# Attention's weighted sums as half-row pairs in two PSUM banks, side work in lumps of two matmuls, head norms twelve steps behind

## The diff under test

Units and buffers stay; the inside of a step, the order on TensorE and the evacuation differ.

- A latent unit's 18 steps are two halves of nine; a step takes 4 key tiles for 128 queries instead of 2 for 256. Scores are eight 64-row matmuls of 128 columns, weighted sums sixteen 64-row matmuls of 129 columns: rows 0 to 63 of a key tile go to one bank of pO, rows 64 to 127 to the other. A prompt unit has two steps instead of one (Exp over half as much), so there are 1184 steps instead of 1168.
- VectorE takes the sums out twice per unit: a copy of the first bank, then an add of the second. The next half's first sums wait for both.
- Side work stands between scores and weighted sums, two matmuls of a gate or two convolution parts at a time, at steps 0, 1, 3, 4, 6 and 7 of a half's nine (0 to 7 in the first half of every second unit).
- Scaling by the head norm comes 12 steps after the unit's end instead of 5, the transpose at least 14 instead of 8.

```diff
--- before.py
+++ after.py
@@ -651,12 +651,18 @@
         n += 18
         if i % 4 == 3:
             p = i // 4
-            out.append((1, p % 4, TS + (p // 4) * TP, 1, p, n))
-            n += 1
+            out.append((1, p % 4, TS + (p // 4) * TP, 2, p, n))
+            n += 2
     return out
 
 
-NSTEP = 64 * 18 + 16
+NSTEP = 64 * 18 + 16 * 2
+
+
+def p2_part(u, s):
+
+    kind, _, _, ns, _, _ = p2_units()[u]
+    return s // (ns // 2), s % (ns // 2), 2 if kind else 4
 
 
 def p2_owner():
@@ -664,12 +670,21 @@
     return [(u, s) for u, (_, _, _, ns, _, _) in enumerate(p2_units()) for s in range(ns)]
 
 
-SIDE_PARTS = {"stat": (1, 0.95), "gate": (8, 0.216), "conv": (8, 0.30), "outT": (1, 0.20), "row": (2, 0.9), "col": (2, 1.3), "ckT": (2, 0.25)}
+SIDE_PARTS = {"stat": 1, "gate": 4, "conv": 4, "outT": 1, "row": 2, "col": 2, "ckT": 2}
+LAG = 12
+
+
+def p2_lumps():
+
+    out = []
+    for u, (_, _, _, ns, _, n0) in enumerate(p2_units()):
+        for sub in range(2):
+            f, half = n0 + sub * (ns // 2), ns // 2
+            out += [f] if half == 1 else range(f, f + 8) if u % 2 == 0 and sub == 0 else [f, f + 1, f + 3, f + 4, f + 6, f + 7]
+    return [n for n in out if n >= 12]
 
 
 def p2_side():
-
-
 
     work = []
     mod = [("row", 0), ("row", 1), ("col", 2), ("col", 3), ("col", 4), ("col", 5), ("row", 6), ("row", 7)]
@@ -684,35 +699,24 @@
             if (4 * g + q) % 3 == 0 and 0 <= x < 8:
                 work.append((mod[x][0], mod[x][1], 0))
     work.append(("stat", NG - 1, 0))
-    total = sum(SIDE_PARTS[w[0]][0] * SIDE_PARTS[w[0]][1] for w in work)
-    rate = total / (NSTEP - 60)
-    ends = {n + ns - 1 + 8: u for u, (_, _, _, ns, _, n) in enumerate(p2_units())}
-    out, owed, pending = [], 0.0, []
-    cur = None
+    ends = {n + ns - 1 + LAG + 2: u for u, (_, _, _, ns, _, n) in enumerate(p2_units())}
+    lumps = set(p2_lumps())
+    out, pending, cur = [], [], None
     for n in range(NSTEP + 16):
-        owed += rate
         if n in ends:
             pending.append(ends[n])
-        while True:
+        if n in lumps and (work or cur is not None):
             if cur is None:
-                if pending:
-                    out.append(("outT", pending.pop(0), 0, [n]))
-                    continue
-                if not work or n < 12:
-                    break
                 kind, a, b = work.pop(0)
                 cur = [kind, a, b, []]
-            if owed <= 0:
-                break
-            parts, cost = SIDE_PARTS[cur[0]]
             cur[3].append(n)
-            owed -= cost
-            if len(cur[3]) == parts:
+            if len(cur[3]) == SIDE_PARTS[cur[0]]:
                 out.append(tuple(cur))
                 cur = None
-        if n < 12:
-            owed = 0.0
-    assert cur is None and not work and not pending
+        if cur is None and (n in lumps or n >= NSTEP - 20):
+            while pending:
+                out.append(("outT", pending.pop(0), 0, [n]))
+    assert cur is None and not work and not pending, (cur, len(work), pending)
     return out
 
 
@@ -1066,14 +1070,15 @@
             if kind == 1 and h == 0:
                 j = (q0 - TS) // TP
                 T.wait_ge(k.ld_kvp[j % 2], 48 * (j // 2 + 1))
-        if n == 16:
+        if n == 8:
             T.wait_ge(k.ckT_evac, 2)
         if n >= 2:
             T.wait_ge(k.exp_done, n - 1)
-        for t in range(2):
+        sub, ss, nt = p2_part(u, s)
+        for t in range(nt):
             for a in range(2):
-                last = T.matmul(b.pS[n % 2][:, a, t * QB:(t + 1) * QB], lhsT=keys(u, 2 * s + t)[a * 64:(a + 1) * 64, :],
-                                rhs=b.qTt[u % 4][a * 64:(a + 1) * 64, :], start=True, stop=True)
+                last = T.matmul(b.pS[n % 2][:, a, t * 128:(t + 1) * 128], lhsT=keys(u, nt * ss + t)[a * 64:(a + 1) * 64, :],
+                                rhs=b.qTt[u % 4][a * 64:(a + 1) * 64, sub * 128:(sub + 1) * 128], start=True, stop=True)
         last.then_inc(k.s_mm, 1)
 
     def weighted(n):
@@ -1085,17 +1090,16 @@
             T.wait_ge(k.vones, 5)
             T.wait_ge(k.ld_cv, 16 * NCT)
         T.wait_ge(k.exp_done, n + 1)
-        for a in range(2):
-            if s == 0 and u >= 1:
-                T.wait_ge(k.o_evac, 2 * (u - 1) + a + 1)
-            for t in range(2):
-                for qc in range(2):
-                    last = T.matmul(b.pO[:, a, qc * VW:qc * VW + 129],
-                                    lhsT=b.PT[n % 4][:, a * 512 + t * QB + qc * 128:a * 512 + t * QB + (qc + 1) * 128],
-                                    rhs=values(u, 2 * s + t), start=(s == 0 and t == 0 and qc == 0),
-                                    stop=(s == ns - 1 and t == 1), skip_group_check=True)
-            if a == 0 and s == ns - 1:
-                last.then_inc(k.av_half, 1)
+        sub, ss, nt = p2_part(u, s)
+        if ss == 0 and 2 * u + sub >= 1:
+            T.wait_ge(k.o_evac, 2 * (2 * u + sub))
+        for t in range(nt):
+            for a in range(2):
+                for r in range(2):
+                    last = T.matmul(b.pO[:, r, a * VW:a * VW + 129],
+                                    lhsT=b.PT[n % 4][64 * r:64 * r + 64, a * 512 + t * 128:a * 512 + (t + 1) * 128],
+                                    rhs=values(u, nt * ss + t)[64 * r:64 * r + 64, :], start=(ss == 0 and t == 0 and a == 0),
+                                    stop=(ss == ns // 2 - 1 and t == nt - 1), skip_group_check=True)
         last.then_inc(k.av_mm, 1)
 
     def side_part(m, p):
@@ -1109,7 +1113,8 @@
                 T.wait_ge(k.ld_h[g % 2], 16 * (g // 2 + 1))
             if p == 0 and g == 0 and j % 4 == 0:
                 T.wait_ge(k.ld_w[j // 4], 32)
-            last = T.matmul(px[:], lhsT=b.wg[:, p, j * 128:(j + 1) * 128], rhs=b.hTw[g % 2][:, p, :], start=(p == 0), stop=(p == 7))
+            for kk in range(2 * p, 2 * p + 2):
+                last = T.matmul(px[:], lhsT=b.wg[:, kk, j * 128:(j + 1) * 128], rhs=b.hTw[g % 2][:, kk, :], start=(kk == 0), stop=(kk == 7))
         elif kind == "conv":
             x = 4 * g + j
             if p == 0:
@@ -1117,11 +1122,12 @@
             if x == 0 and p == 0:
                 T.wait_ge(k.wc_done, 2)
             segs = p2_conv_segments(g)
-            for o0, w0, nt, t0 in segs:
-                for jj in range(4):
-                    last = T.matmul(px[32 * jj:32 * jj + 32, o0:o0 + nt], lhsT=b.Wc[:, p, 4 * j + jj, :],
-                                    rhs=b.xc[x % 2][:, jj, w0 + 4 * p:w0 + 4 * p + nt], start=(p == 0 and o0 == 0), stop=(p == 7),
-                                    tile_position=(0, 32 * jj), skip_group_check=True)
+            for q in range(2 * p, 2 * p + 2):
+                for o0, w0, nt, t0 in segs:
+                    for jj in range(4):
+                        last = T.matmul(px[32 * jj:32 * jj + 32, o0:o0 + nt], lhsT=b.Wc[:, q, 4 * j + jj, :],
+                                        rhs=b.xc[x % 2][:, jj, w0 + 4 * q:w0 + 4 * q + nt], start=(q == 0 and o0 == 0), stop=(q == 7),
+                                        tile_position=(0, 32 * jj), skip_group_check=True)
         elif kind == "outT":
             T.wait_ge(k.onb_done, g + 1)
             pv = px[:].bitcast(BF16)
@@ -1162,14 +1168,14 @@
     for n in range(NSTEP + 16):
         if n + 2 < NSTEP:
             scores(n + 2)
-        if n < NSTEP:
-            weighted(n)
         for m in range(len(side)):
             for p in range(len(side[m][3])):
                 if side[m][3][p] == n:
                     if m < 2 and p == 0:
                         T.wait_ge(k.ckT_evac, m + 1)
                     side_part(m, p)
+        if n < NSTEP:
+            weighted(n)
     phase_end(T, k, 2)
 
 
@@ -1184,11 +1190,17 @@
 
 def p2_scalar(nc, k):
     S, b = nc.scalar, k.p2
+    units, owner = p2_units(), p2_owner()
     for n in range(NSTEP):
         S.wait_ge(k.s_mm, n + 1)
         if n >= 4:
             S.wait_ge(k.av_mm, n - 3)
-        S.activation(out=b.PT[n % 4][:], in_=b.pS[n % 2][:].rearrange("p a q -> p (a q)"), func=AF.Exp, scale=0.125).then_inc(k.exp_done, 1)
+        u, st = owner[n]
+        if units[u][0] == 0:
+            S.activation(out=b.PT[n % 4][:], in_=b.pS[n % 2][:].rearrange("p a q -> p (a q)"), func=AF.Exp, scale=0.125).then_inc(k.exp_done, 1)
+        else:
+            S.activation(out=b.PT[n % 4][:].rearrange("p (a q) -> p a q", a=2)[:, :, 0:256], in_=b.pS[n % 2][:, :, 0:256],
+                         func=AF.Exp, scale=0.125).then_inc(k.exp_done, 1)
     phase_end(S, k, 2)
 
 
@@ -1199,20 +1211,22 @@
     convs = [m for m, w in enumerate(side) if w[0] == "conv"]
     outs = [m for m, w in enumerate(side) if w[0] == "outT"]
 
-    def take(u):
-        oc = b.ocp[u % 2]
-        if u >= 2:
+    def take(u, sub):
+        oc, v = b.ocp[u % 2], 2 * u + sub
+        kind, h, q0, ns, i, n0 = units[u]
+        if u >= 2 and sub == 0:
             V.wait_ge(k.o_step, 6 * (u - 2) + 3)
```

(24 more changed lines are left out.)

## What the kernel has to compute

```python
def diff_attention(q, k, v, lam):
    ...
        s1 = jnp.einsum('bqhd,bkhd->bhqk', qblk[..., :QK_DIM], k1).astype(jnp.float32) * scale
        s2 = jnp.einsum('bqhd,bkhd->bhqk', qblk[..., QK_DIM:], k2).astype(jnp.float32) * scale
        a = jax.nn.softmax(s1, axis=-1) - lam * jax.nn.softmax(s2, axis=-1)
        return jnp.einsum('bhqk,bkhv->bqhv', a.astype(v.dtype), v)
...
    o = diff_attention(q, keys, vals, lam)
    o = rmsnorm(o, lp['w_head_norm']) * (1.0 - lam_init)
    attn_out = o.reshape(B, T, ATTN_W) @ lp['w_attn_proj']
    glu = u[..., :CONV_CH] * jax.nn.sigmoid(u[..., CONV_CH:])
    cv = jax.nn.silu(layernorm(dwconv(glu, lp['w_conv_dw']), lp['conv_ln_g'], lp['conv_ln_b']))
    conv_out = cv @ lp['w_conv_proj']
    merged = jax.nn.sigmoid(g[..., :D_MODEL]) * attn_out + jax.nn.sigmoid(g[..., D_MODEL:]) * conv_out
```

## Where the time went without the edit

| | us |
|---|---|
| median of 3 runs (3717.21 to 4148.44) | 3719.01 |
| the profiled execution | 3722.43 |
| its span on the slowest core (core 7) | 3720.9 |
| spans of the 8 cores | 3685.4 to 3720.9 |
| TensorE matmul busy | 3448.0 (93%) |
| ScalarE busy | 2213.2 (59%), of it Exp of the scores 1187.8 in 1168 instructions |
| VectorE busy | 1728.8 (46%) |
| weighted sums (line 1093), first and last matmul | 503.3 and 2098.6 |
| 1100 to 1200 us: weighted matmuls, 8 to a step | 606 |
| the same stretch: Exps, their busy time | 76, 77.3 |
| mean granted TensorE clock, core 7 | 0.959 |

### Its profile

How to read it: one execution, slowest core, us unless ns; L and a number is a source line. 1 busy time by engine, 2 the same in 40 slices (tenths; PEclk the granted TensorE clock), 3 DMA queues, 4 the chain that set the end, 5 groups by cost and what they waited for, 6 DMA issues and landing times.

```text
span 3720.9 us, 77552 instructions; the slowest of 8 cores (3685.4 to 3720.9 us)
## 1 busy us (share of the span) xinstructions
PE 3448.0 (93%) x27032; PEld 1796.2 (48%) x27032; DVE 1728.8 (46%) x2990; ACT 2213.2 (59%) x3108; POOL 1081.2 (29%) x1174
## 2 busy tenths in 40 slices
PE   7999959999999999899999699929999999998898
PEld 6555435555545555455555344414444444444443
DVE  1555214443344343223333256516766667665665
ACT  1766547777777777677777655225555555553553
POOL 0000012313123131321321266613333333333233
PEclk9999979999999999999999799959999999999899
DMA  8545493454434343833310389751111211111111
GB/s 190 149 140 156 148 183 63 98 96 107 66 88 97 83 114 70 112 70 69 69 58 26 113 283 305 248 169 40 43 66 58 68 41 42 66 52 47 36 57 40
DMA packets 305939, 374.61 MB, mean 101 GB/s; under 512 B 91886, under 2 KB 241226, under 8 KB 304730
## 3 DMA queue, kind: packets, MB, share of 16 engines
q1 hardware_dynamic: 241066, 320.31, 28.6%
q0 software_dynamic: 64496, 49.33, 10.0%
HBM read 287.03 MB, written 133.91 MB: 113 GB/s over the span
## 4 chain that ended last, share of the span: by engine, by line
PE 67%; POOL 8%; issue 7%; ACT 6%; DMA 6%; DVE 4%; SPq 1%; POOLq 0%; ACTq 0%; DVEq 0%
PE pO L1093 16%; PE pS L1075 9%; PE pD L1722 9%; PE pX L1112 7%; POOL actT L1680 6%; PE pM L55 3%; PE pa L55 3%; PE pb L55 3%; PE pX L1122 3%; ACT ta L1814 3%; ACT ta L1793 3%; PE pq L55 2%; PE pk L55 2%; PE pv L55 2%; PE pB L55 2%
## 5 line engine op out<-in xcount | busy, mean ns | idle before, releaser
L1191 ACT ACTIVATE PT<-pS 128x1024 bf16<-128x1024 f32 x1168 | 1187.8, 1026 | 436.3 <-PE pS L1075 416.7
L1093 PE MATMUL pO<-Vh,PT 128*128 128x129 bf16 x8192 | 667.6, 225 | 0.6 <-DVE ocp L1209 0.2
L1093 PEld LDWEIGHTS pO<-Vh,PT 128*128 128x128 bf16 x8192 | 484.1, 99 | 228.5 <-issue 226.9
L1112 PE MATMUL pX<-hTw,wg 128*128 128x512 bf16 x1280 | 410.2, 382 | 23.9 <-DVE gt L1258 18.8
L1680 POOL TENSOR_TENSOR actT<-ta,tb 128x510 bf16<-128x510 f32 (+2 forms) x242 | 284.2, 1174 | 481.3 <-ACT ta L1793 397.4
L1075 PE MATMUL pS<-qTt,kTh 64*128 64x256 bf16 x4096 | 412.2, 281 | 10.9 <-DMA qTt<-qT_scr 10.1
L1722 PE MATMUL pD<-wdn,actT 128*128 128x512 bf16 (+2 forms) x1804 | 399.9, 380 | 4.1 <-POOL actT L1680 4.1
L1876 DVE SCALAR_TENSOR_TENSOR ta<-pa,colsC,ta 128x510 f32<-128x510 f32 (+2 forms) x484 | 339.2, 701 | 106.2 <-ACT ta L1814 79.6
L1814 ACT ACTIVATE ta<-pa,colsC 128x510 f32<-128x510 f32 (+2 forms) x242 | 157.4, 651 | 376.3 <-POOL actT L1680 305.3
L1876 DVE SCALAR_TENSOR_TENSOR tb<-pb,colsC,tb 128x510 f32<-128x510 f32 (+2 forms) x484 | 337.8, 698 | 28.4 <-DVE tb L1876 2.3
L1258 DVE CAST gt<-pX 128x512 bf16<-128x512 f32 x160 | 110.4, 690 | 473.5 <-PE pX L1112 288.0
(11 more groups left out here) (185 smaller groups left out, 4532.4 us busy)
## 6 DMA issues: line engine op xcount, KB each, us to landing
xt<-xs SPq DMA_DIRECT2D x40, 512.0 KB, 5.3
g_scr<-gt SPq DMA_DIRECT2D x160, 128.0 KB, 1.8
gr<-g_scr SPq DMA_DIRECT2D x80, 256.0 KB, 6.5
x3t<-xs SPq DMA_DIRECT2D x40, 512.0 KB, 5.9
x_scr<-x1t SPq DMA_DIRECT2D x40, 512.0 KB, 3.7
xh<-x_scr SPq DMA_DIRECT2D x39, 512.0 KB
xc<-gluT_scr SPq DMA_DIRECT2D x128, 135.0 KB, 3.1
wr<-w_ada SPq DMA_DIRECT2D x8, 2048.0 KB, 10.1
```

The costliest lines, as they stand in the source:

```text
L1093: last = T.matmul(b.pO[:, a, qc * VW:qc * VW + 129], lhsT=b.PT[n % 4][:, a * 512 + t * QB + qc * 128:a * 512 + t * QB + (qc + 1) * 128], r ...
L1112: last = T.matmul(px[:], lhsT=b.wg[:, p, j * 128:(j + 1) * 128], rhs=b.hTw[g % 2][:, p, :], start=(p == 0), stop=(p == 7))
L1191: S.activation(out=b.PT[n % 4][:], in_=b.pS[n % 2][:].rearrange("p a q -> p (a q)"), func=AF.Exp, scale=0.125).then_inc(k.exp_done, 1)
```

## Timing with the edit

New time over old: 1.0192, so slower.

The changed kernel takes 3788.67 us (median, 3775.82 to 3804.6) against 3718.62: ratio 1.0192, 95% interval 1.0138 to 1.0246. It is slower by about 1.9% where 3.9% faster was forecast; whether by more than 2% the interval leaves open. Times are compared, and traces counted, only where the cores of a die did not all run at a lowered clock.

A forecast was written before the change was run, and what follows sets the result against it. TensorE was taken to bound attention, with ScalarE the next floor at about 1200 us. Shorter steps save 190 us, copy and add give back 45, net 145 us: 3575 us, range 3480 to 3675.

The forecast's parts named there:

- TensorE bounds attention; about 0.1 us is lost at each change between 64-row and 128-row work.: Attention steps: Exp needs 1.026 of 1.37 us, so TensorE bounds; some 0.1 us lost per change of row count, twice a step.
- Half-row pairs overlap as the scores do; 0.72 us for a step without side work and 1.34 with a lump of it.: Attention steps after the change: four score pairs about 0.24 us, eight weighted pairs 0.48; side work adds 0.52 + 0.1.
- The strongest way to a slower kernel that was named: Weighted sums: sixteen half-row matmuls don't overlap, 0.75 us instead of 0.48, about 3890 us; slower by over 2% got 0.10.
- 1.16 us a step instead of 1.32 saves 190 us.: Attention's 1168 steps: mean falls from 1.32 us, taken over 100 us from 1100, to 1.16, saving 190 us.
- Copy and add give back 0.3 us in each of 144 halves of a unit, 45 us.: Ends of halves: copy and add take some 1.1 us against 0.75 of scores and lump, costing 45 us over 144 halves.

## Afterwards

### Why the prediction was wrong

**The main cause.** TensorE ran out of instructions. The change turns the 12 matmuls of scores and weighted sums in a step into 24 (eight of 128 columns and sixteen of half the rows), so its instructions come in 256 blocks of 16 KB during attention instead of 146, one every 6.0 us instead of 10.3. When a block is late, TensorE stands idle, for 2.1 us on the mean and 8.7 at the most. Per core, stalls behind a block grew from 6 to 84 us, and the time at the lower clock level from 90 to 145 us; at half speed, half of that growth is lost, 28 us by estimate. Of the 37 stretches at the lower level on the slowest core, 23 begin around such a stall, against 2 of 21 in the kernel before. These 106 us are more than all that the change saves. The kernel before, with its matmuls merely cut into shorter ones until it needed 240 blocks, got 56 us of stalls and took 3803.56 us, 2.4% longer. The changed kernel with full-row weighted sums, 183 blocks, had 19 us of stalls.

**What makes a block late** is other traffic on the DMA engines, mostly GpSimd's transfers that rewrite the MLP weights in bf16 during attention. With them moved behind attention, the changed kernel's stalls fell from 84 to 30 us, its time at the lower clock from 145 to 94, and its attention from 1636 to 1563 us; that of the kernel before only went from 1579 to 1567. The kernel before had slack between blocks, and the change used it up. The Trainium skill ("Runtime: NRT & Kernel Launch", Instruction fetch mechanics) says that instructions arrive in blocks of 16 KiB through the sequencer's own DMA queue and that a boundary's cost is "mostly hidden". By that rule the change would have kept its saving. The trace agrees on the size of a block (5.54 MB in 338 blocks). On the cost it agrees at a block per 10.3 us, with 6 us of stalls, and not at one per 6.0 us, with 84.

**"TensorE bounds attention; about 0.1 us is lost at each change between 64-row and 128-row work."** Right. A step without side work costs 0.89 us in the kernel before, 0.89 in the changed kernel with full-row weighted sums, and 0.68 with half rows.

**"Half-row pairs overlap as the scores do; 0.72 us for a step without side work and 1.34 with a lump of it."** Right: 0.68 and 1.33. The strongest way to a slower kernel that was named, half-row matmuls that don't overlap, did not happen: sixteen took 0.47 us, as eight full ones.

**"1.16 us a step instead of 1.32 saves 190 us."** Too much by about half or more. Work at full speed fell from 1477 to 1396 us, by 81 (by 98 if weight loads during a wait are not counted as work). The step of 1.32 before was an average over 100 us that also held idle time and a clock of 0.98, while the 1.16 after was put together from undisturbed steps. Like with like is 1477 / 1168 = 1.26 against 1396 / 1184 = 1.18. The saving also sits elsewhere than the average says: an undisturbed step with two gate matmuls took 1.32 us before and after, and what gained was above all the 356 steps without side work, 0.21 us each, some 75 us in all by this estimate. With full-row weighted sums nothing was saved (1488 us): every step, with side work or without, then holds at least two changes between 64-row and 128-row work, as before.

**"Copy and add give back 0.3 us in each of 144 halves of a unit, 45 us."** The mechanism and about the size hold. There are 160 halves, as the copy's count says; 137 of them waited on the slowest core, 0.45 us each, 61 us in sum. Idle time outside the stalls rose by 32 us (49 if weight loads are not counted), as other waits went. With the add left out, attention was 56 us shorter.

**What was missing** is the supply of instructions: the prediction put it at nothing, and a slower clock as well. Summed for attention: -81 of work, +32 of waits, +78 of stalls, +28 of clock, together +57 us on the mean core. On the slowest core attention went from 1598 to 1671 us, which is about the measured 70 us. Without stalls and clock the sum is -49 us, about 3670 us, and the forecast of 3575 us would still have been far off, because of the oversized saving.

What stays open: whether the instruction packet waits behind other packets of its DMA engine or for memory wasn't told apart. Nor were GpSimd's transfers tried in smaller pieces.

### What to carry to other kernels

Count instructions as a supply: where a change halves its matmuls' size, take from the profile how many 16 KB instruction blocks the stage will need and how many us each must last, and look at what else is on the DMA engines then. Here 10 us a block was nearly free (6 us of stalls) and 6 us was not (84), beside transfers that filled the engines for some 10 us at a time. Idle time marked issue in the middle of a batch of equal matmuls is the sign of it. And compare a step built from clean rows only with a clean step, not with an average over a window.

### What the runs showed of the hardware that was not expected

- A long stall for instructions costs twice. In the stall of 6.7 us the granted clock fell to its lower level (0.71 over the stall), so the next gate pair took 1.03 us instead of 0.61. Over another of 3.3 us, 599.56 us into the run, it stayed at 1.00. With the transfers moved away, stalls and time at the lower clock fell together.
- The loss grows faster than the rate: 146, 183 and 240 blocks in attention in the kernel before and its two variants with more, shorter matmuls gave 6, 21 and 56 us of stalls.
- Cutting a 512-column gate matmul into four of 128, or a score matmul in two, costs almost nothing in itself: with both, and the convolution cut likewise, the work rose by 12 us in 1477. Of the 93 us that attention grew, the other 81 came with the late instructions.
- Weighted sums as half-row pairs, each with its own weight load, run at the rate of full-row matmuls: sixteen in 0.47 us, against eight in 0.47.
